# Attention by head pairs, with two adaptive-norm sums moved from the input projection into the loop over heads

## The diff under test

In the stream, blocks 5 and 6 of the adaptive norm come one place later: 5 behind the third column block of the input projection, 6 with 7 behind the fourth. VectorE sums 6 and 7 inside the loop over heads, two steps a head, and splits three half-tiles of the output weights after the loop instead of before it. TensorE makes the scores of two heads at a time, and the two heads' products with the values are interleaved. The reduction of block 4 comes behind the second column block, 5 behind the fourth, 6 between the two halves of the output projection, and 7, 8 and 9 behind it.

```diff
--- before.py
+++ after.py
@@ -20,6 +20,7 @@
 FFN = 3584
 NB = FFN // N
 HEADS = 8
+PAIRS = HEADS // 2
 HD = 64
 ROT = 8
 POOLG = 4
@@ -119,8 +120,8 @@
 TURNED = (3, 7)
 ada_halves = [[("ada", j, h) for h in range(2)] for j in range(24)]
 STREAM = sum(ada_halves[0:4], [])
-for _kind, _n, _j in [("ein", 0, 4), ("ein", 1, 5), ("ein", 2, 6), ("ein", 3, 7), ("eout", 0, 8), ("eout", 1, 9)]:
-    STREAM += halves(_kind, [_n]) + ada_halves[_j]
+for _kind, _n, _after in [("ein", 0, [4]), ("ein", 1, []), ("ein", 2, [5]), ("ein", 3, [6, 7]), ("eout", 0, [8]), ("eout", 1, [9])]:
+    STREAM += halves(_kind, [_n]) + sum([ada_halves[_j] for _j in _after], [])
 STREAM += ffn_tiles("f", sum(ada_halves[10:], []))
 STREAM += halves("oin", [0, 2, 4, 6, 1, 3, 5, 7]) + halves("oout", [0, 1])
 AT = {t: n for n, t in enumerate(STREAM)}
@@ -148,7 +149,7 @@
     out += [(("ht", 0, j), 4 + j % 4) for j in range(4)]
     for n in range(4):
         out += [(("ein", n, t), 2 * (n % 2) + t) for t in range(NT)]
-        out += [(("ada", j), 7) for j in {1: [4], 2: [5], 3: [6]}.get(n, [])]
+        out += [(("ada", j), 7) for j in {1: [4], 3: [5]}.get(n, [])]
     out += [(("qkt", j), 2 + j) for j in range(4)]
     out += [(("score", 0), 0)]
     for h in range(HEADS + 2):
@@ -162,7 +163,7 @@
             out += [(("pt", h - 1), 2 + (h - 1) % 2)]
         if h >= 2 and h % 2 == 1:
             out += [(("pv", (h - 2) // 2), 4 + (h - 2) // 2 % 2)]
-    out += [(("ada", 7), 7)] + [(("y", 0, t, n), 2 * t + n) for n in range(2) for t in range(NT)] + [(("ada", j), 7) for j in (8, 9)]
+    out += [(("y", 0, t, n), 2 * t + n) for n in range(2) for t in range(NT)] + [(("ada", j), 7) for j in (6, 7, 8, 9)]
     out += [(("ht", 1, j), 4 + j % 4) for j in range(4)]
     for b in range(NB + 1):
         if b:
@@ -822,8 +823,8 @@
 
             for n in range(4):
                 dense([("ein", n, t) for t in range(NT)], ("ein", n, 0), lhs_tile, use=("h", 0) if n == 0 else None)
-                if n:
-                    ada_reduce(3 + n)
+                if n in (1, 3):
+                    ada_reduce(4 + n // 2)
             pe.wait_ge(roped, NT)
             for j in range(4):
                 transposes(("qkt", j), [proj[:, t, c * P:(c + 1) * P] for c in (2 * j, 2 * j + 1) for t in range(NT)])
@@ -849,46 +850,53 @@
                 wait_free(pe, name)
                 signal_filled(pe.matmul(bank(name)[:, 0:TOK], poolw[:, g, :], pooled[:, g % 2, :], start=True, stop=True), name)
 
-            def scores(h):
-                lo = HD * (h % 2)
-                q, k = qkT[lo:lo + HD, h // 2, :], qkT[lo:lo + HD, 4 + h // 2, :]
-                name = ("score", h)
-                wait_free(pe, name)
-                pe.matmul(bank(name)[:, 0:P], q[:, 0:P], k[:, 0:P], start=True, stop=True)
-                signal_filled(pe.matmul(bank(name)[:, P:3 * P], q[:, P:TOK], k[:, 0:TOK], start=True, stop=True), name)
+            def score_pair(pair):
+                qk = []
+                for h in (2 * pair, 2 * pair + 1):
+                    lo = HD * (h % 2)
+                    wait_free(pe, ("score", h))
+                    qk.append((qkT[lo:lo + HD, h // 2, :], qkT[lo:lo + HD, 4 + h // 2, :]))
+                for i, (q, k) in enumerate(qk):
+                    pe.matmul(bank(("score", 2 * pair + i))[:, 0:P], q[:, 0:P], k[:, 0:P], start=True, stop=True)
+                for i, (q, k) in enumerate(qk):
+                    name = ("score", 2 * pair + i)
+                    signal_filled(pe.matmul(bank(name)[:, P:3 * P], q[:, P:TOK], k[:, 0:TOK], start=True, stop=True), name)
 
             def weigh_values(pair):
 
                 name = ("pv", pair)
                 wait_free(pe, name)
-                for h in (2 * pair, 2 * pair + 1):
+                heads = (2 * pair, 2 * pair + 1)
+                for h in heads:
                     wait_emptied(pe, ("pt", h))
-                    lo = HD * (h % 2)
-                    v = [proj[:, t, 2 * N + h * HD:2 * N + (h + 1) * HD] for t in range(NT)]
-                    pe.matmul(bank(name)[lo:lo + HD, 0:TOK], v[0], pT[:, h % 4, 0:TOK], start=True, stop=False)
-                    mm = pe.matmul(bank(name)[lo:lo + HD, P:TOK], v[1], pT[:, h % 4, TOK:3 * P], start=False, stop=True)
+                v = [[proj[:, t, 2 * N + h * HD:2 * N + (h + 1) * HD] for t in range(NT)] for h in heads]
+                for i, h in enumerate(heads):
+                    pe.matmul(bank(name)[HD * i:HD * i + HD, 0:TOK], v[i][0], pT[:, h % 4, 0:TOK], start=True, stop=False)
+                for i, h in enumerate(heads):
+                    mm = pe.matmul(bank(name)[HD * i:HD * i + HD, P:TOK], v[i][1], pT[:, h % 4, TOK:3 * P], start=False, stop=True)
                 signal_filled(mm, name)
 
-            scores(0)
-            for h in range(HEADS + 2):
-                if h + 1 < HEADS:
-                    scores(h + 1)
-                if h % 2 == 0 and h // 2 < POOLG:
-                    pool_windows(h // 2)
-                if h % 2 == 1 and h // 2 < POOLG:
-                    mix_pooled(h // 2)
-                if 1 <= h <= HEADS:
-                    pe.wait_ge(normed, h)
-                    transposes(("pt", h - 1), [prob[:, (h - 1) % 2, i * P:(i + 1) * P] for i in range(3)])
-                if h >= 2 and h % 2 == 1:
-                    weigh_values((h - 2) // 2)
+            score_pair(0)
+            for pair in range(PAIRS + 1):
+                if pair < POOLG:
+                    pool_windows(pair)
+                if pair:
+                    for h in (2 * pair - 2, 2 * pair - 1):
+                        pe.wait_ge(normed, h + 1)
+                        transposes(("pt", h), [prob[:, h % 2, i * P:(i + 1) * P] for i in range(3)])
+                if pair + 1 < PAIRS:
+                    score_pair(pair + 1)
+                if pair < POOLG:
+                    mix_pooled(pair)
+                if pair:
+                    weigh_values(pair - 1)
             for g in range(POOLG):
                 wait_emptied(pe, ("mix", g))
             for n in range(2):
                 dense([("y", 0, t, n) for t in range(NT)], ("eout", n, 0), lhs_tile, use=("o", 0) if n == 0 else None)
                 if n == 0:
-                    ada_reduce(7)
-            for j in (8, 9):
+                    ada_reduce(6)
+            for j in (7, 8, 9):
                 ada_reduce(j)
 
 
@@ -1240,7 +1248,7 @@
 
 
             for n in range(4):
-                split_until(ahead("ein", n))
+                split_until(ahead("ein", n) if n < 3 else last_half("ein", 3) + 1)
                 for t in range(NT):
                     copy_out(("ein", n, t), proj[:, t, n * N:(n + 1) * N])
                 if n == 1:
@@ -1266,6 +1274,8 @@
                 if h >= 2 and h % 2 == 1:
                     pair = (h - 2) // 2
                     copy_out(("pv", pair), oT[:, pair, :], width=TOK)
+                if h >= HEADS - 2:
+                    split_until(last_half("ein", 3) + 1 + h - (HEADS - 3))
             for j in range(4):
                 split_pair(oT, j, ("pv", 2 * j + 1) if j < 2 else ("mix", 2 * j - 3))
             split_until(ahead("eout", 1))
@@ -1620,12 +1630,14 @@
                 wait_filled(dve, name, it)
                 hand_over(dve.tensor_copy(out, bank(name, it)[:, 0:width]), name, it)
 
-            def ada_sum(j):
+            def ada_sum(j, rows=range(KD)):
 
                 if j >= ACC_RING:
                     wait_filled(dve, ("ada", j - ACC_RING))
                 a = acc[:, j % ACC_RING, :]
                 for i, k in enumerate(SUMMED if j < FIRST_ADA else range(KD)):
+                    if k not in rows:
+                        continue
                     n = AT[("ada", j, k // 4)]
                     if k % 4 == 0:
                         wait_tile(dve, n)
@@ -1789,8 +1801,8 @@
 
             for t in range(NT):
                 rope(t)
-            advance(ahead("ein", 3))
-            take_until(7)
+            advance(last_half("ein", 3) + 1)
+            take_until(6)
             for h in range(HEADS + 1):
                 if h < HEADS:
                     name = ("score", h)
@@ -1800,12 +1812,15 @@
                     hand_over(ins, name)
                     link(dve.tensor_reduce(nmax[:, h, 0:1], s[:, 0:P], AX.X, ALU.max, negate=True))
                     tell(dve.tensor_reduce(nmax[:, h, 1:2], s[:, P:3 * P], AX.X, ALU.max, negate=True), maxed)
+                    ada_sum(6 + h // 4, range(2 * (h % 4), 2 * (h % 4) + 2))
                 if h:
                     g = h - 1
                     dve.wait_ge(exped, 2 * h)
                     link(dve.reciprocal(rden[:, g, :], den[:, g, :]))
                     link(ts(prob[:, g % 2, 0:P], prob[:, g % 2, 0:P], rden[:, g, 0:1], None, ALU.mult))
                     tell(ts(prob[:, g % 2, P:3 * P], prob[:, g % 2, P:3 * P], rden[:, g, 1:2], None, ALU.mult), normed)
+            stream_at[0] += 4
```

(1 more changed line is left out.)

## The program it belongs to

```python
mod = c_act @ ada_w[layer] + ada_b[layer]
sh1, sc1, gt1, sh2, sc2, gt2 = jnp.split(mod, 6, axis=-1)
h = _rmsnorm(x, mix_pre_g) * (1.0 + sc1) + sh1
proj = h @ w_in                                   # 1024 x 2048
q, k, v, u = jnp.split(proj, [512, 1024, 1536], axis=-1)
q, k = _partial_rope(q), _partial_rope(k)         # 8 heads of 64
o_a = _dilated_mixture(q, k, v)
o_b = _multiscale_pool(u, pool_w, pool_scale)     # 4 groups of 128 channels
y = jnp.concatenate([o_a, o_b], axis=-1) @ w_out
x = x + gt1 * _rmsnorm(y, mix_post_g)
h = _rmsnorm(x, ffn_pre_g) * (1.0 + sc2) + sh2    # then a SwiGLU, then layer 1 (DeltaNet, 8 experts)
```

## Where the time went without the edit

| | |
|---|---|
| time, median of 3 runs | 1757.86 us (1756.82 to 1758.27) |
| the profiled execution, its own time | 1758.31 us |
| its span in the profile | 1756.4 us |
| mean granted TensorE clock | 0.953 |
| busy TensorE / VectorE / ScalarE | 1628.9 / 1444.0 / 1119.1 us |
| 44 to 88 us: busy TensorE / VectorE, clock, DMA share | 37.05 / 40.11 us, 0.95, 1.00 |
| 88 to 132 us: the same | 39.19 / 27.55 us, 0.74, 0.42 |
| 132 to 176 us: the same | 33.41 / 34.06 us, 0.84, 0.58 |
| 220 to 264 us: the same | 44.00 / 35.81 us, 1.00, 0.83 |

### One profiled run, no edit

One profiled execution on the slowest core, in us unless ns is written; L12 is line 12 of the kernel. 1 busy time (PEld: TensorE's weight loads), 2 busy tenths in 40 slices (PEclk: granted clock), 3 DMA queues, 4 the chain that ended last, 5 costly groups with the idle time before them and its releaser, 6 DMA issues.

```text
span 1756.4 us, 23335 instructions
## 1 busy us (share of the span) xinstructions
PE 1628.9 (93%) x8402; PEld 1352.2 (77%) x8402; DVE 1444.0 (82%) x1702; ACT 1119.1 (64%) x1344; POOL 102.1 (6%) x117
## 2 busy tenths in 40 slices
PE   6887999997978977699999999999999999999996
PEld 6666788886868766588888888888888888888885
DVE  5967888877584774599899899899899998998996
ACT  2454444443542522388888888888888888887885
POOL 0000000000151530000000000000000000000000
PEclk9978999999888978799999999999999999999998
DMA  9945888895221401199899999899899899998992
GB/s 348 360 146 204 299 300 291 317 327 191 99 94 34 160 2 55 42 364 369 325 374 363 329 360 380 321 361 388 314 365 379 322 365 353 346 369 316 375 368 96
DMA packets 215842, 490.45 MB, mean 279 GB/s; under 512 B 10300, under 2 KB 11816, under 8 KB 215720
## 3 DMA queue, kind: packets, MB, share of 16 engines
q1 hardware_dynamic: 213096, 482.80, 76.1%
q0 software_dynamic: 1152, 4.19, 0.7%
q10 hardware_dynamic: 1472, 1.89, 0.3%
HBM read 487.81 MB, written 1.05 MB: 278 GB/s over the span
## 4 chain that ended last, share of the span: by engine, by line
PE 80%; DVE 9%; ACT 3%; issue 3%; DMA 2%; POOL 1%; SPq 0%; DVEq 0%; ACTq 0%; POOLq 0%
PE bank L705 24%; PE bank L707 23%; PE bank L706 23%; PE bank L756 2%; PE bank L1090 2%; DVE scratch L2129 1%; PE bank L954 1%; DVE acc L1637 1%; PE bank L962 1%; DMA ring<-in_even_w_in 1%; DVE wl L1679 1%; DMA ring<-in_ada_w 1%; POOL scratch L1556 1%; DVE scratch L1930 1%; ACT scratch L1411 1%
## 5 line engine op out<-in xcount | busy, mean ns | idle before, releaser
L1185 ACT ACTIVATE wh<-ring 128x1024 fp32r<-128x1024 f32 x820 | 861.8, 1060 | 351.5 <-PE bank L707 322.2
L1679 DVE TENSOR_TENSOR wl<-ring,wh 128x1024 fp32r<-128x1024 f32 x820 | 973.9, 1222 | 120.3 <-ACT wh L1185 90.9
L705 PE MATMUL bank<-wh,LH 128*128 128x512 f32 x1376 | 552.1, 401 | 24.5 <-DVE wl L1679 14.9
L707 PE MATMUL bank<-wh,LL 128*128 128x512 f32 x1376 | 541.3, 393 | 0.0
L706 PE MATMUL bank<-wl,LH 128*128 128x512 f32 x1376 | 540.7, 393 | 0.0
L705 PEld LDWEIGHTS bank<-wh,LH 128*128 128x128 f32 x1376 | 262.0, 190 | 85.6 <-DVE wl L1679 23.6
L707 PEld LDWEIGHTS bank<-wh,LL 128*128 128x128 f32 x1376 | 261.4, 190 | 56.5
L706 PEld LDWEIGHTS bank<-wl,LH 128*128 128x128 f32 x1376 | 262.2, 191 | 52.8 <-issue 0.7
L705 PE MATMUL bank<-wh,actTh 128*128 128x512 f32 x560 | 218.8, 391 | 1.5 <-DVE actTl L1825 1.5
L707 PE MATMUL bank<-wh,actTl 128*128 128x512 f32 x560 | 218.0, 389 | 0.0
L706 PE MATMUL bank<-wl,actTh 128*128 128x512 f32 x560 | 217.9, 389 | 0.0
(11 more groups left out here) (251 smaller groups left out, 1086.0 us busy)
## 6 DMA issues: line engine op xcount, KB each, us to landing
ring<-in_odd_moe_w_gate SPq DMA_DIRECT2D x112, 1024.0 KB, 7.3
ring<-in_odd_moe_w_up SPq DMA_DIRECT2D x112, 1024.0 KB, 7.0
ring<-in_odd_moe_w_down SPq DMA_DIRECT2D x112, 1024.0 KB, 7.1
ring<-in_ada_w SPq DMA_DIRECT2D x48, 1024.0 KB, 6.6
ring<-in_odd_w_in SPq DMA_DIRECT2D x16, 1024.0 KB, 5.3
ring<-in_even_ffn_w_gate SPq DMA_DIRECT2D x14, 1024.0 KB, 6.6
ring<-in_even_ffn_w_up SPq DMA_DIRECT2D x14, 1024.0 KB, 5.2
ring<-in_even_ffn_w_down SPq DMA_DIRECT2D x14, 1024.0 KB, 7.5
```

Of the source, the lines that this page charges most:

```text
L705: pe.matmul(out, hi, wh[:, w, cols], start=start, stop=False)
L707: return pe.matmul(out, lo, wh[:, w, cols], start=False, stop=stop)
L1185: act.activation(wh[:, g % PARTS, :], w, ACT.Copy).then_inc(hi_ready, 1)
L1679: tt(wl[:, s, :], w, wh[:, s, :].bitcast(F32), ALU.subtract).then_inc(lo_ready, 1)
```

## On the chip

Run time went up by 0.89%.

The changed kernel takes 1772.75 us, the median of 4 runs (1770.41 to 1775.78), against 1758.07 us (1756.82 to 1759.78) for the kernel before: a ratio of 1.0089 with a 95% interval of 1.0074 to 1.0104, so 14.7 us slower. The profiled execution took 1770.41 us, the fastest of the four; its span is 1768.5 us, against 1756.4 us for that of the kernel before, so the two profiles differ by 12.1 us and not by 14.7.

What follows compares the result with a forecast made beforehand. The prediction took TensorE as the engine the end follows, held by VectorE where the change acts. Its terms, -6 + 3 + 1 + 7.7 + 2 + 9.5 = +17, gave 1775 us, range 1768 to 1782.

Steps and rivals of the forecast that it cites:

- An earlier start of the attention: Input projection: two sums (12 us) leave the stretch, fourth column block starts at about 80 us, not 85.7: -6.
- The loop over heads and its tail: Loop over heads: VectorE sets the pace at 3.8 us a head, +3; three splits moved behind it, +1.
- The wait ahead of the second half: Output projection: TensorE waits for reading block 6, a sum (6.0) and a split (1.2): +7.7, +2 low clock.
- The sum of block 9 and three splits between the last product and the output pass: Behind the output projection: sum 9 waits for the reduction of 7, then sum and splits delay the output pass: +9.5.
- nothing later gives it back: After the output pass: the +17 us stays to the end, as the feed-forward stage is held by TensorE.
- The other side: Late waits hide behind prefetched work, pairing shortens the loop, only the earlier start remains: about 1751 us; faster by over 0.2%: 0.03.

## Looking back

### Why the prediction was right, and which steps of it failed

The main cause, stated outright: the kernel became 14.7 us slower because TensorE's reductions of the adaptive-norm blocks 6 and 7 were issued one stage too late, not because sums were put into the loop over heads. VectorE goes through its program in order, and ahead of the sum of block 8 it has to read the reduction of block 6, ahead of the sum of block 9 that of block 7. With block 6 reduced behind the first half of the output projection, VectorE stood idle for 11.23 us while TensorE worked, and then TensorE stood for 7.49 us while VectorE summed and split. The second time VectorE idled 10.13 us, and its output pass came 9.6 us later behind the last products. With only these two reductions issued earlier, 6 ahead of the output projection and 7 between its halves, the kernel took 1754.65 us instead of 1772.75; with only the two reductions made late in the kernel before, it took 1773.79 us against 1757.19. The Trainium skill, "PSUM — Partial Sum Buffer", under "Engine vs sequencer instructions", states that VectorE's queue is strictly first in, first out; the trace agrees: nothing of the sum of block 8 started in those 11.23 us, though with block 6 reduced earlier it began at 139.8 us, directly behind the split ahead of it, instead of at 149.6.

- **An earlier start of the attention, forecast at -6 us.** The direction was right: the fourth column block started at 81.4 us instead of the forecast 80 (85.7 before), and the first scores came 4.9 us earlier. In two more kernels with the same program up to that point they came 6.7 and 3.4 us earlier (96.54 and 99.87 against 103.28), so a single profile does not size this term better than that.
- **The loop over heads and its tail, forecast at +3 and +1 us with VectorE setting the pace at 3.8 us a head: the sum came out, its parts did not.** Together they measured +3.4 us (37.13 against 33.71). But up to VectorE's last head the loop grew by only 0.9 us (29.92 against 29.06), and the tail with the three splits by 2.6 us (7.21 against 4.65). VectorE did set the pace, without idle time and at 3.73 us a head; what was wrong is the pace to compare with. The forecast took 3.56 us from six heads that end with the short last one, which has no scores behind it; over the first six steps the kernel before needed 3.66 us and the changed one 3.68. That 3 + 1 fits 3.4 is in part luck.
- **What that stretch hides.** Pairing alone shortened it by 5.0 us, to 28.68; with the sums and the splits behind the loop it is 8.4 us longer than that. The prediction gave pairing no term of its own.
- **The wait ahead of the second half, forecast at +7.7 and +2 for the low clock behind it.** Measured: +7.5 and +1.7. With block 6 alone reduced earlier, the time fell by 8.6 us, to 1764.17.
- **The sum of block 9 and three splits between the last product and the output pass, forecast at +9.5.** Measured: +9.6.
- **The step that failed outright: "nothing later gives it back".** At the output pass the changed kernel was 17.6 us behind, close to the forecast +17, but its profiled execution ends only 12.1 us behind, and the medians differ by 14.7 us. Of the 5.5 us, 1.9 came back in the first block of the feed-forward stage, which took 11.65 us instead of 13.56 because the granted clock was 1.00 there and not 0.85, and 3.0 in the first block of layer 1 (42.63 against 45.66), whose first matmul took 0.47 us and not 0.77; the remaining 0.6 was not traced. The first of these appears also with only the two reductions made late (11.66 us) and with block 6 alone reduced earlier (11.64); the second appears in no other kernel (45.49 to 45.62 us in the four others with part of the change) and is not to be counted on. The feed-forward stage is held by TensorE, as the prediction said, but a stage that TensorE holds can still run at another clock.
- **The other side**, that the waits hide behind prefetched work and only the earlier start remains, needed work that VectorE could reach. There was none: everything after the read of block 6 stood behind it in its own program.

The time, 1772.75 us against a forecast of 1775 (1768 to 1782), came out 2.3 us lower; the clock in the feed-forward block, 1.9 us in the profiled execution, is the one part of that difference that other kernels show as well.

### What to carry to other kernels

When work that one engine hands to another is moved later, move its whole chain of hand-overs and ask at each consumer what stands behind it in its own program: two small reads (0.16 us each here), each ahead of a 6 us sum, cost 17 to 18 us, as their producers had been placed behind whole matmul stages. Place the small producer ahead of the long stage that its reader would otherwise wait through; here ahead of the output projection and between its halves was early enough. And time two parts of a change apart: pairing was worth 3.3 us by itself, the moved sums on top of it nothing that the runs can tell, and together with two late reductions they looked like a loss of 14.7 us.

### What the runs showed of the hardware that was not expected

In the feed-forward stage, a longer idle time of TensorE ahead of the stage went with a higher clock in it. Behind the output projection of the kernel before, the granted clock was as follows in three successive stretches (columns as above): the output pass, the turning of the result, the first feed-forward block.

```profile
162.70:170.00 7.30, 0.99 (x8) 0.90 (x8) 6.42 (x10) 2.68 (x6) 2.13 (x7) 0.69 0.39 147
170.00:175.00 5.00, 3.68 (x16) 3.28 (x16) 2.41 (x6) 2.41 (x5) 0.60 (x2) 0.50 0.00 0
175.00:188.70 13.70, 13.07 (x49) 10.37 (x49) 13.10 (x18) 8.07 (x11) 0.00 (x0) 0.85 0.59 197
```

In the kernel after, with the 9.6 us of sum and splits ahead of them:

```profile
170.60:180.20 9.60, 1.02 (x8) 0.97 (x8) 9.25 (x13) 0.49 (x2) 2.91 (x4) 0.67 0.58 183
180.20:187.60 7.40, 1.83 (x8) 1.78 (x8) 6.51 (x10) 2.30 (x4) 1.08 (x3) 0.50 0.49 188
187.60:192.70 5.10, 3.50 (x16) 3.26 (x17) 2.52 (x5) 2.52 (x5) 0.59 (x2) 0.68 0.00 0
192.70:204.40 11.70, 11.18 (x49) 8.98 (x49) 11.09 (x16) 7.97 (x11) 0.00 (x0) 1.00 0.54 183
```

Where the clock had been at its lower level (0.50, 1.2 GHz) already through the output pass, it rose during the sixteen turning matmuls (0.68) and was at the full 2.4 GHz for the whole next block. Where it fell later, the turning matmuls ran wholly at the lower level and the next block began at it. The kernels with block 6 alone early and with the late reductions alone, which have the same 8.6 us wait, show the full clock too (blocks of 11.64 and 11.66 us); those without it, with both reductions early and with pairs alone, show 13.23 and 13.62 us. Why this is so no run here isolates, and it is not a rule that longer idling helps. In the first block of layer 1, TensorE had idled 6.92 us and then turned in 3.68 us in both profiles, and yet the block took 45.66 us before and 42.63 after. And in the fourth column block, behind the same wait of 2.6 us in the same program, nine matmuls of the changed kernel ran slowly (0.63 us each for most) and none with both reductions early (0.50, then 0.39 to 0.40), which is 1.6 us up to the first scores (16.96 against 15.37).

Pairing also changed the clock of the loop: 0.87 in the stretch with pairs alone against 0.70 in the same stretch of the kernel before, with TensorE busy for 18.28 and 28.04 us. How much of the 5.0 us is the time of scores run together and how much is clock was not separated.
